# Decoder layer step: sample rows put last behind the final output projection, state stores and an index ramp issued earlier

**Profiler page.** One profiled execution on the slowest core, in us unless ns is written; L12 is line 12 of the kernel. 1 busy time (PEld: TensorE's weight loads), 2 busy tenths in 40 slices (PEclk: granted clock), 3 DMA queues, 4 the chain that ended last, 5 costly groups with the idle time before them and its releaser, 6 DMA issues. The chain is left out here.

```text
span 1113.5 us, 13179 instructions
## 1 busy us (share of the span) xinstructions
PE 975.8 (88%) x5077; PEld 786.4 (71%) x5077; DVE 753.9 (68%) x1020; ACT 510.1 (46%) x706; POOL 240.1 (22%) x261
## 2 busy tenths in 40 slices
PE   4499999999999799999998724899999899999764
PEld 2298979899999667665554424688888778888521
DVE  3450129988999925445542349699999689999547
ACT  4451241132121633432322103588888688888524
POOL 0000000000000000000000003366667756666320
PEclk9699999999999986989989856899999989999877
DMA  7953711112110720111114193599999979997585
GB/s 275 379 204 114 281 39 38 39 3 73 39 38 1 245 62 19 60 57 58 57 57 136 66 270 151 215 374 390 363 404 372 376 298 385 399 367 281 204 337 208
DMA packets 65491, 215.37 MB, mean 193 GB/s; under 512 B 14304, under 2 KB 35440, under 8 KB 47230
## 3 DMA queue, kind: packets, MB, share of 16 engines
q1 hardware_dynamic: 54622, 197.52, 47.9%
q0 software_dynamic: 10800, 16.93, 4.2%
HBM read 202.81 MB, written 34.49 MB: 213 GB/s over the span
## 5 line engine op out<-in xcount | busy, mean ns | idle before, releaser
L1344 DVE TENSOR_TENSOR elo<-eraw,ehi 128x1024 fp32r<-128x1024 f32 x148 | 174.2, 1220 | 0.0
L1962 DVE SCALAR_TENSOR_TENSOR z<-z,wdT 128x1024 f32<-128x1024 f32 x120 | 144.7, 1279 | 0.0
L1253 ACT ACTIVATE ehi<-eraw 128x1024 fp32r<-128x1024 f32 x148 | 144.6, 1068 | 0.0
L2053 PE MATMUL ps<-hhi,whi 128*128 128x344 f32 x576 | 124.2, 324 | 6.2 <-ACT hhi L1823 3.2
L2053 PE MATMUL ps<-hhi,wlo 128*128 128x344 f32 x576 | 123.5, 323 | 0.0
L2053 PE MATMUL ps<-hlo,whi 128*128 128x344 f32 x576 | 122.8, 322 | 0.0
L1804 ACT ACTIVATE z<-ps 128x1032 f32<-128x1032 f32 x24 | 24.8, 1035 | 212.7 <-PE ps L2053 203.5
L2053 PEld LDWEIGHTS ps<-hhi,whi 128*128 128x128 f32 x576 | 98.1, 191 | 9.0 <-issue 6.0
L1180 POOL IOTA ioti<- 128x128 int32 x1 | 0.2, 240 | 482.8 <-DVE marks L1330 482.8
L2053 PEld LDWEIGHTS ps<-hhi,wlo 128*128 128x128 f32 x576 | 98.6, 191 | 0.0
L2053 PEld LDWEIGHTS ps<-hlo,whi 128*128 128x128 f32 x576 | 97.0, 190 | 0.2 <-DVE hlo L1933 0.2
(11 more groups left out here) (393 smaller groups left out, 1699.6 us busy)
## 6 DMA issues: line engine op xcount, KB each, us to landing
eraw<-in_w_gate SPq DMA_DIRECT2D x37, 1024.0 KB, 7.7
eraw<-in_w_up SPq DMA_DIRECT2D x37, 1024.0 KB, 13.1
draw<-in_w_down SPq DMA_DIRECT2D x36, 1024.0 KB, 12.8
wada<-in_w_ada SPq DMA_DIRECT2D x24, 1024.0 KB, 9.6
wraw<-in_w_in SPq DMA_DIRECT2D x12, 1024.0 KB, 5.4
y<-expert_results SPq DMA_DIRECT2D x8, 1024.0 KB, 8.2
xt<-in_x_prompt SPq DMA_DIRECT2D x8, 512.0 KB, 5.8
wout<-in_w_out SPq DMA_DIRECT2D x1, 4096.0 KB, 15.6
```

Of the source, the lines that this page charges most:

```text
L1253: act.activation(ehi[:, b, :, k, :], eraw[:, wb(e), :, k, :], ACT.Copy).then_inc(sem("ehi_ready"), 1)
L1344: dve.tensor_tensor(elo[:, wb(e), :, k, :], eraw[:, wb(e), :, k, :], ehi[:, b, :, k, :].bitcast(F32), ALU.subtract)\
L1962: dve.scalar_tensor_tensor(out=z[:, GB0 + b, PAD:SC], in0=z[:, U0 + b, w:w + T], scalar=wdT[:, b, w:w + 1], in1=z[:, GB0 + b, PAD:SC], op0 ...
L2053: mm = pe.matmul(ps[0:n, bank + c, 0:TW], w(k), h[:, k, c * TW:(c + 1) * TW], start=first, stop=last)
```

**Starting point.**

- median of 3 runs: 1107.31 us (1101.33 to 1107.74)
- profiled execution: its time, its span: 1115.27 us, 1113.5 us
- TensorE (PE) busy, mean granted clock: 975.8 us (88%), 0.922
- VectorE (DVE) busy: 753.9 us (68%)
- ScalarE (ACT) busy: 510.1 us (46%)
- GpSimd (POOL) busy: 240.1 us (22%)
- HBM read and written: 202.81 MB, 34.49 MB

**Computes.**

```python
x = x + g1[:, None] * (jnp.concatenate([hm, hc], axis=-1) @ w_out)          # 1024 x 1024
h2 = rms_norm(x, norm2_g) * (1 + sc2[:, None]) + sh2[:, None]
# hier_moe(h2): top-1 of 4 groups, top-2 of its 8 experts
g_logits = h2 @ w_grp + b_grp
e_logits = (h2 @ w_er + b_er).reshape(N, N_GROUPS, EXP_PER_GROUP)
...
for grp in range(N_GROUPS):                       # 32 experts of width 256
    hid = silu(einsum('nd,edf->nef', x, w_gate[sl])) * einsum('nd,edf->nef', x, w_up[sl])
    out = out + einsum('nef,efd->nd', hid * combine[:, sl, None], w_down[sl])
x = x + g2[:, None] * moe
# also returned: the mLSTM states C and n of the prompt and of the samples
```

**Change tried.** The order of the tiles becomes plain, so the samples are last. The samples' h2 gets a buffer of its own, `h2s`, over tiles that have been stored by then. The tail on TensorE puts the projection of tile 7 right behind the samples' projection, before the transposes of tile 6. The state stores are issued ahead of the store of tile 7. The ramp is made at the kernel's start in a buffer that lives throughout, and its cast is moved ahead of the tail; the routing waits for the logits instead.

```diff
-    order = list(range(NC_ - 1)) + [NC_, NC_ - 1]
+    order = list(range(NT))
...
+        stH = ExitStack()
+        h2s = sb(stH, "h2s", [S, D])
+        stH.close()
...
     (act_rest)
-            for j in range(NC_ - 2, NT):
-                tile_stats(j, rows[order[j]])
-                if j == NC_ - 2:
-                    sample_rows()
-                tile_h2T(j, rows[order[j]])
+            tile_stats(NC_ - 2, P)
+            sample_rows()
+            tile_h2T(NC_ - 2, P)
+            tile_stats(NC_ - 1, P)
+            tile_stats(NC_, S)
+            tile_h2T(NC_ - 1, P)
+            tile_h2T(NC_, S)
...
     (tile_h2)
+                out = h2 if n == P else h2s
+                if n == S:
+                    dve.wait_ge(sem("out_done"), 16 * 4)
+                elif i:
                     dve.wait_ge(sem("h2_out"), 16 * i)
                     dve.wait_ge(sem("h2T_ps"), i)
...
     (dve_rest)
-            for j in range(NC_ - 2, NT):
-                tile_x2(j, rows[order[j]])
-                if j == NC_ - 2:
-                    tile_logits(j - 1, P)
-                tile_h2(j, rows[order[j]])
-                if j > NC_ - 2:
-                    tile_logits(j - 1, rows[order[j - 1]])
-            tile_logits(NT - 1, rows[order[NT - 1]])
+            dve.wait_ge(step("iota_ready"), after("iota_ready"))
+            chain.last(dve.tensor_copy(iot[:, :], ioti[:, :]))
+            tile_x2(NC_ - 2, P)
+            tile_logits(NC_ - 3, P)
+            tile_h2(NC_ - 2, P)
+            tile_x2(NC_ - 1, P)
+            tile_x2(NC_, S)
+            tile_h2(NC_ - 1, P)
+            tile_logits(NC_ - 2, P)
+            tile_h2(NC_, S)
+            tile_logits(NC_ - 1, P)
+            tile_logits(NC_, S)
...
     (pe_rest)
             router(NC_ - 3, P)
             sample_out_proj()
+            out_proj(NC_ - 1, 0, KD)
             h2_transpose(NC_ - 2, P)
+            sample_sum()
             router(NC_ - 2, P)
-            sample_sum()
-            out_proj(NC_ - 1, 0, KD)
-            h2_transpose(NC_ - 1, S)
-            router(NC_ - 1, S)
-            h2_transpose(NC_, P)
-            router(NC_, P)
+            h2_transpose(NC_ - 1, P)
+            router(NC_ - 1, P)
+            h2_transpose(NC_, S)
+            router(NC_, S)
...
     (moe_pool: the iota moves to the kernel's start)
             pool.wait_ge(step("stage1_over"), after("stage1_over"))
-            pool.iota(ioti[:, :], ...).then_inc(step("iota_ready"), 1)
             pool.memset(xg[:, :, :], 0.0).then_inc(sem("xg_zero"), 1)
...
     (moe_dve)
             signal("stage1_over")
-            dve.wait_ge(step("iota_ready"), after("iota_ready"))
-            chain(dve.tensor_copy(iot[:, :], ioti[:, :]))
+            dve.wait_ge(sem("logit_ready"), NT)
...
     (sync)
                 load(x2[0:rows[t], b, :], x_d[t], f"xr_in{b}")
+                if j == NT - 1:
+                    sp.wait_ge(step("mlstm_done"), after("mlstm_done"))
+                    load(C_p.rearrange("h d e -> d h e"), caug[:, :, 0:DH], "state_out")
+                    load(n_p.rearrange("h d -> d h"), caug[:, :, DH], "state_out")
                 if j >= 1:
                     store_tile(sp, j - 1)
...
             store_tile(sp, NT - 1)
-            sp.wait_ge(step("mlstm_done"), after("mlstm_done"))
-            load(C_p.rearrange("h d e -> d h e"), caug[:, :, 0:DH], "state_out")
-            load(n_p.rearrange("h d -> d h"), caug[:, :, DH], "state_out")
             moe_loads(sp)
```

More of the change, by code:

```diff
@@ L78 @@
     "POOL": (
-        "gate_zeroed iota_ready"),
+        "iota_ready gate_zeroed"),
 }
@@ L183, in build @@
         passed = sb(ctx, "passed", [1, 2])
+        iot = sb(ctx, "iot", [P, P])
+        ioti = sb(ctx, "ioti", [P, P], I32)
         ovx = sb(ctx, "ovx", [1, NOV + 2], I32)
@@ L277, in build @@
         stR = ExitStack()
-        iot = sb(stR, "iot", [P, P])
-        ioti = sb(stR, "ioti", [P, P], I32)
         ga_ = sb(stR, "ga_", [P, NT, NG])
@@ L328, in store_tile @@
             sp.wait_ge(sem("h2_ready"), j + 1)
-            sp.dma_start(h2_dram[t * P:t * P + rows[t], :], h2[0:rows[t], :]).then_inc(sem("h2_out"), 16)
+            sp.dma_start(h2_dram[t * P:t * P + rows[t], :], (h2 if t < NC_ else h2s)[0:rows[t], :]).then_inc(sem("h2_out"), 16)
         def bc(ap, n):
@@ L693, in tile_h2 @@
                 dve.wait_ge(sem("rs2_ready"), i + 1)
-                if i:
+                out = h2 if n == P else h2s
+                if n == S:
+                    dve.wait_ge(sem("out_done"), 16 * 4)
+                elif i:
                     dve.wait_ge(sem("h2_out"), 16 * i)
                     dve.wait_ge(sem("h2T_ps"), i)
-                chain(dve.scalar_tensor_tensor(out=h2[0:n, :], in0=x2[0:n, b, :], scalar=ssq[0:n, b, 1:2], in1=bc_(1),
+                chain(dve.scalar_tensor_tensor(out=out[0:n, :], in0=x2[0:n, b, :], scalar=ssq[0:n, b, 1:2], in1=bc_(1),
                                                op0=ALU.mult, op1=ALU.mult))
-                dve.tensor_tensor(h2[0:n, :], h2[0:n, :], bc_(2), ALU.add).then_inc(sem("h2_ready"), 1)
+                dve.tensor_tensor(out[0:n, :], out[0:n, :], bc_(2), ALU.add).then_inc(sem("h2_ready"), 1)
             def tile_logits(i, n):
@@ L946, in h2_transpose @@
                     pe.wait_ge(sem("h2T_ready"), i)
+                rows_of = h2 if n == P else h2s
                 for k in range(KD):
-                    mm = pe.transpose(ps[:, 2 + k // 4, (k % 4) * P:(k % 4) * P + n], h2[0:n, :].rearrange("t (p k) -> t p k", k=KD)[:, :, k],
+                    mm = pe.transpose(ps[:, 2 + k // 4, (k % 4) * P:(k % 4) * P + n], rows_of[0:n, :].rearrange("t (p k) -> t p k", k=KD)[:, :, k],
                                       ident[0:n, 0:n])
@@ L1179, in moe_pool @@
             pool.wait_ge(step("stage1_over"), after("stage1_over"))
-            pool.iota(ioti[:, :], pattern=[[1, P]], base=0, channel_multiplier=0).then_inc(step("iota_ready"), 1)
             pool.memset(xg[:, :, :], 0.0).then_inc(sem("xg_zero"), 1)
@@ L1750, in _ @@
             pool.iota(tokid[:, :, :], pattern=[[1, 2], [2 * P, NT]], base=0, channel_multiplier=2).then_inc(sem("consts"), 1)
+            pool.iota(ioti[:, :], pattern=[[1, P]], base=0, channel_multiplier=0).then_inc(step("iota_ready"), 1)
             pool.wait_ge(sem("ada_used"), NAG * KD)
```

**Outcome.** New time over old: 0.9892, so faster.

| | before | after |
|---|---|---|
| median | 1107.94 us (13 runs, 1101.33 to 1111.38) | 1095.92 us (13 runs, 1088.52 to 1100.94) |
| ratio | | 0.9892, 95% interval 0.9872 to 0.9911 |
| profiled execution: its time, its span | 1115.27 us, 1113.5 us | 1100.45 us, 1098.7 us |
| mean granted clock in it | 0.922 | 0.929 |

The account below looks back on a forecast made before the run. Bound by one chain: samples' projection, last tile's projection, residual and norm, state stores' landing, then ramp and cast. Routing some 11 us earlier, less up to 1 us for the clearing: net 10.4 us, giving 1096.9 us (1090.5 to 1102.5).

Parts of the forecast that it names:

- the state stores together: Between chunk loop and routing: their landing, until 650.1, 6.7 us after the last router product, leaves the chain.
- The starting time of the routing: Start of routing: logits complete at about 641.5 us, so the routing starts some 11 us earlier.
- The last projection starts 6.0 us earlier: Tail on TensorE: last projection starts where the samples' projection ends, at 609.8 instead of 615.9, and ends at 623.8.
- The samples' residual delays the last tile's norm: Tail: the samples' two residual operations, 1.22 us each, stand ahead of that norm and add an estimated 1.2 us.
- Samples' transposes, copy and product behind the last tile: Tail, after the last tile's router product: these add 2 to 4 us in all.
- TensorE falls to a granted clock of 0.50 in its pause: Tail: TensorE's clock fell to 0.50 once it idled here before, and probably does again.
- The clearing: Start of routing: GpSimd's clearing of the gather buffer now meets the first routing operations, costing up to 1 us.
- Nothing was given back later: Routing and experts: same chain as before, weights asked for earlier, so nothing expected to be given back.
- the opposing case: End of stage: state stores or weights hold up the last h2 stores, a shifted expert phase loses the rest; about 1109 us.

**Why the prediction was right.**

**The main cause is that the state stores no longer end the stage.** Before, the last router logits were complete at 643.65 us and the routing waited until 650.11 for two stores of 256 KB and 2 KB that had been queued last. In the changed kernel, as in the one with only the stores and the ramp moved, the stage ends 0.1 us after the last logits. With the stores (and the small ramp) moved up alone and everything else as before, the kernel was 7.5 us faster (4.8 to 10.3), and 7.4 us by its trace, counted from the start of the samples' projection to the token lists. With everything changed but the stores, it was 6.1 us faster (3.1 to 9.1), and its first reduction again waited 4.35 us for them. The two gains add up to 13.6 us (13.3 by the traces, against 10.1 for the whole): the ramp is in both, and in the run with the stores put back these landed 10.8 instead of 13.1 us after their issue, for a reason that no run shows.

By the traces the whole splits like this: the last logits are complete 2.9 us earlier after the start of the samples' projection, 6.4 us of waiting for stores are gone (6.5 to 0.1), the ramp and its cast take 2.2 us less, and the routing's first operations take 1.3 us more. That makes 10.2 us; the rounded sums, 79.6 and 69.5, give 10.1.

**It was mostly the small store.** The 256 KB store landed at 646.1 us in one trace of the kernel before and 0.9 us ahead of the last logits in the other (637.65 against 638.54); the store of 2 KB landed last in both, 12.6 and 13.2 us after its issue. So about 4 of the 6.5 us in the first trace, and all of the 7.1 us in the second, were spent on it alone. The prediction speaks of the state stores together; whether moving the small one by itself would have been enough was not tried.

**The starting time of the routing was forecast well.** The prediction let it start at 641.5 us in the time of the first trace of the kernel before, 35.2 us after the samples' projection began; in a second trace of the changed kernel, in which that projection ran at full clock, it came 34.7 us after. The forecast's terms, against a second trace of either kernel:

- The last projection starts 6.0 us earlier, right behind the samples' projection: measured 6.1 us (9.61 us behind the start of the samples' projection before, 3.55 after).
- The samples' residual delays the last tile's norm by 1.2 us: measured 0.85 us, from 4.28 to 5.13 us between the projection's end and the norm.
- Samples' transposes, copy and product behind the last tile cost 2 to 4 us: measured 2.6 us, from 633.25 to 635.89. Of the 6.1 us only 2.85 are left where the last logits are complete, which is why the reordering is the smaller part of the gain.
- TensorE falls to a granted clock of 0.50 in its pause and the last products are slow: 0.64 in the pause and 0.50 behind it, with 3.63 us for the last tile's product as before.

**The clearing was a little worse than forecast.** I took off up to 1 us because GpSimd's clearing of the gather buffer now meets the first routing operations. It cost 1.3 us (34.8 instead of 33.5 us from the routing's first reduction to the token lists); with the clearing held back the cost went away (33.4). So of the 2.24 us between the end of the stage and the first reduction that the ramp and its cast had cost, only about 0.9 were there to be won (0.5 in the trace with the ramp put back, 70.0 against 69.5 us): the cast had been slow because of the same clearing (1.80 us beside it, 0.22 us where it stands now), and the delay moved to the next operation of the kind. The routing's start came 0.5 us earlier than forecast and the clearing cost about 0.8 us more than the 0.5 us that the sum had for it, so two small errors nearly cancel in the forecast of 10.4 us. The Trainium skill, "SBUF — State Buffer", section "Who interferes with whom", says that casts and tensor-scalar operations can enter a mode that shares a port pair with GpSimd and then block for the whole instruction, while a reduction never does and a tensor operation with two SBUF inputs only meets GpSimd's reads. The trace agrees: 1.50 us for the scalar operation, 0.20 us for the tensor operation that ran within the same clearing; no reduction ran within it.

**Nothing was given back later, and the opposing case did not come.** The prediction's way to no gain had the early state stores or the weight loads hold up the last h2 stores. The stage's end was marked at 636.75 us, 0.11 us after the last logits operation ended, so no store was waited for. From the lists to the end the kernel takes 427.6 and 426.4 us in the two traces before, 427.1 and 424.7 in the two after.

**The size.** I forecast 10.4 us; the runs gave 12.0 us (9.9 to 14.2), and the traces give 10.1 us (69.5 against 79.6) and, between the two that started alike, 10.5 at the lists and 12.3 at the end. The interval of the runs holds the traces' 10.1 us too, so the difference of 1 to 2 us needn't be real; no mechanism for it was found, and none is claimed. The forecast time (1096.9 us) lies closer to the measured one (1095.9) than the gains do because the 13 runs of the kernel before came out 0.6 us above the three that the forecast started from; that is luck. The forecast gave 0.51 to a time within 1% and 0.44 to one faster by more than 1%; the measured ratio, 0.9892 (0.9872 to 0.9911), lies at the border between them and decides for neither. The difference of 14.8 us between the first two traces must not be read as the effect: 5.9 of it arose ahead of the samples' projection, before the reordered tail, and a second trace of the unchanged kernel started that projection at 601.2 instead of 606.3 us.

**What to carry to other kernels.**

Look for the wait that ends a stage and ask whether what it waits for could have been issued long ago: these stores had their data ready at 603 us, were issued at 637, and cost 6.5 us of plain waiting. A small store can be the one that lands last, so look at each store's time to landing and not at its size. The gains of parts that are put in or left out one at a time need not add up to that of the whole; split each trace into the same few stretches to see which part is counted twice. Compare two traces from a common event close to the change, and take a second trace of the kernel before, ahead of explaining any difference upstream of it.

**What the runs showed of the hardware.**

- The state store of 2 KB is slower than the one of 256 KB beside it. In the changed kernel, with little other traffic, the larger landed in 2.9 us and the smaller, 512 values of 4 bytes that do not lie side by side, in 9.5 us (10.3 in a second trace), each counted from its issue. In the old place, with weight loads queued behind them, they took 9.0 and 12.6 us in one trace, 5.7 and 13.2 in another. The Trainium skill, "DMA: Bandwidth & Descriptors", section "Rules for kernel authors", states that a non-contiguous last dimension becomes one descriptor per element; the times fit that, but no run here changed the layout of this store.
- A VectorE cast of 128x128 values took 0.22 us alone and 1.80 us beside a GpSimd clearing of 128x2048 values (1.81 us), and a scalar operation on 128x36 values 0.18 us alone and 1.50 us beside it, while a tensor operation on 128x36 values took 0.20 us in either place.
- The granted clock fell inside the samples' projection in three of eight traces (5.25 or 5.29 us instead of 3.55), with the same instructions around it in the changed kernel's two traces. What decides it was not found.
